# Gate and up weights of the experts as chunks of one matrix with 8 KB rows

## The edit

Gate and up chunk j now holds four k of one matrix: chunk 0 is gate k 0 to 3, chunk 1 up k 0 to 3, chunk 2 gate k 4 to 7, chunk 3 up k 4 to 7. Each comes in one transfer whose rows are 8 KB, and PE uses the chunks in that order. A chunk is still 128 x 2048 elements and used by twelve matmuls.

```diff
+    def of(self, j):
+        return j % 2, j // 2
+
     def part(self, buf, j):
 
         if j in self.GU:
-            return buf[:, 0:2, 2 * j * DE:2 * (j + 1) * DE]
+            m, q = self.of(j)
+            return buf[:, m, 4 * q * DE:4 * (q + 1) * DE]
         return buf[:, self.DOWN, 2 * (j - self.DN[0]) * D:2 * (j - self.DN[0] + 1) * D]
 
     def load(self, sp, e, j):
 
         if j in self.GU:
-            for m, w in ((self.GATE, self.d["w_gate"]), (self.UP, self.d["w_up"])):
-                src = w.rearrange("e (p k) n -> e p (k n)", p=P)[bass.ds(e, 1), :, 2 * j * DE:2 * (j + 1) * DE]
-                sp.dma_start(self.raw[:, m, 2 * j * DE:2 * (j + 1) * DE], src.rearrange("a p n -> p (a n)")).then_inc(self.loaded[j], 16)
+            m, q = self.of(j)
+            w = self.d["w_up"] if m == self.UP else self.d["w_gate"]
+            src = w.rearrange("e (p k) n -> e p (k n)", p=P)[bass.ds(e, 1), :, 4 * q * DE:4 * (q + 1) * DE]
+            sp.dma_start(self.part(self.raw, j), src.rearrange("a p n -> p (a n)")).then_inc(self.loaded[j], 16)
...
     def split_hi(self, act, i, j):
-        act.wait_ge(self.loaded[j], (32 if j in self.GU else 16) * (i + 1))
+        act.wait_ge(self.loaded[j], 16 * (i + 1))
...
                 for j in GU:
                     pe.wait_ge(lo[j], i + 1)
-                    for k in (2 * j, 2 * j + 1):
-                        x = (xTh[:, k, :], xTl[:, k, :])
-                        for out, m in ((G, GATE), (U, UP)):
-                            cols = slice(k * DE, (k + 1) * DE)
-                            mm = product(pe, out, x, (Wh[:, m, cols], Wl[:, m, cols]), k == 0, k == KD - 1)
+                    m, q = X.of(j)
+                    for k in range(4 * q, 4 * q + 4):
+                        cols = slice(k * DE, (k + 1) * DE)
+                        mm = product(pe, U if m == UP else G, (xTh[:, k, :], xTl[:, k, :]), (Wh[:, m, cols], Wl[:, m, cols]),
+                                     k == 0, k == KD - 1)
                     mm.then_inc(used[j], 1)
```

## The computation

```python
def expert_block(args):
    xb, e = args
    return (jax.nn.silu(xb @ w_gate[e]) * (xb @ w_up[e])) @ w_down[e]

ys = lax.map(expert_block, (xs, block_e)).reshape(n_rows, d)
return jnp.zeros((t, d), hf.dtype).at[row_tok].add(ys * row_w[:, None])
```

## Where the time went without the edit

| | |
|---|---|
| time, median of 3 runs | 1552.27 us (1550.93 to 1560.89) |
| span of the profiled execution | 1547.7 us |
| PE busy | 1291.4 us, 83% |
| PE weight load busy | 1040.4 us, 67% |
| VectorE busy | 880.8 us, 57% |
| ScalarE busy | 687.4 us, 44% |
| GpSimd busy | 513.9 us, 33% |
| DMA packets, bytes | 76930, 270.02 MB |
| weight transfers, gate / up / down | 128 / 128 / 64, of 512 / 512 / 1024 KB |
| their median time from issue to landing | 6.8 / 8.3 / 11.5 us |

### Its profile

How to read it: one execution, slowest core, us unless ns; L and a number is a source line. 1 busy time by engine, 2 the same in 40 slices (tenths; PEclk the granted TensorE clock), 3 DMA queues, 4 the chain that set the end, 5 groups by cost and what they waited for, 6 DMA issues and landing times. The chain is left out here.

```text
span 1547.7 us, 18439 instructions
## 1 busy us (share of the span) xinstructions
PE 1291.4 (83%) x6280; PEld 1040.4 (67%) x6280; DVE 880.8 (57%) x1070; ACT 687.4 (44%) x792; POOL 513.9 (33%) x407
## 2 busy tenths in 40 slices
PE   5899999994799995889608888898888889888884
PEld 3677777783688884778506766676676677666663
DVE  4233333445444443446545877767678876777772
ACT  4233333444433331311125655565665655665551
POOL 1211111101224332011334454555453444544351
PEclk9899999997899996899758999999999999999997
DMA  6000000006212111653136888887898788889862
GB/s 233 0 22 21 21 22 21 7 8 212 89 35 69 35 42 36 229 216 121 55 126 222 297 306 296 318 278 289 313 337 297 281 306 291 297 312 341 305 215 59
DMA packets 76930, 270.02 MB, mean 174 GB/s; under 512 B 16960, under 2 KB 18896, under 8 KB 68688
## 3 DMA queue, kind: packets, MB, share of 16 engines
q1 hardware_dynamic: 67152, 252.53, 44.7%
q0 software_dynamic: 9728, 16.82, 4.3%
HBM read 256.42 MB, written 29.65 MB: 185 GB/s over the span
## 5 line engine op out<-in xcount | busy, mean ns | idle before, releaser
L1629 DVE TENSOR_TENSOR expert_l<-weights_raw,expert_h 128x2048 fp32r<-128x2048 f32 x159 | 417.1, 2652 | 110.2 <-ACT expert_h L1625 110.2
L1625 ACT ACTIVATE expert_h<-weights_raw 128x2048 fp32r<-128x2048 f32 x192 | 368.0, 1919 | 191.4 <-PE pair L100 132.8
L98 PE MATMUL pair<-expert_h,e_xth 128*128 128x512 f32 x512 | 212.8, 416 | 42.1 <-DVE e_xtl L1848 42.1
L100 PE MATMUL pair<-expert_h,e_xtl 128*128 128x512 f32 x512 | 208.2, 407 | 0.0
L99 PE MATMUL pair<-expert_l,e_xth 128*128 128x512 f32 x512 | 208.2, 407 | 0.0
L1629 POOL TENSOR_TENSOR expert_l<-weights_raw,expert_h 128x2048 fp32r<-128x2048 f32 x33 | 157.1, 4760 | 24.3 <-ACT expert_h L1625 24.3
L98 PEld LDWEIGHTS pair<-expert_h,e_xth 128*128 128x128 f32 x512 | 100.5, 196 | 73.8 <-issue 42.4
L1724 POOL DMA_INDIRECT out_dram<-e_y,e_ix_y x32 | 85.2, 2664 | 146.9 <-DVE e_y L1859 141.2
L1789 PE MATMUL pair<-e_ident,e_xg 128*128 128x128 f32 x256 | 39.8, 303 | 97.3 <-DMA e_xg<-hn_dram,e_ix 56.7
L100 PEld LDWEIGHTS pair<-expert_h,e_xtl 128*128 128x128 f32 x512 | 99.4, 194 | 24.4
L99 PEld LDWEIGHTS pair<-expert_l,e_xth 128*128 128x128 f32 x512 | 100.1, 196 | 21.7
(11 more groups left out here) (275 smaller groups left out, 2508.2 us busy)
## 6 DMA issues: line engine op xcount, KB each, us to landing
weights_raw<-w_gate_dram SPq DMA_DIRECT2D x128, 512.0 KB, 6.8
weights_raw<-w_up_dram SPq DMA_DIRECT2D x128, 512.0 KB, 8.3
weights_raw<-w_down_dram SPq DMA_DIRECT2D x64, 1024.0 KB, 11.5
a_raw<-w_in_dram SPq DMA_DIRECT2D x8, 768.0 KB, 5.5
weights_raw<-w_in_dram SPq DMA_DIRECT2D x8, 640.0 KB, 5.6
a_x<-x_dram SPq DMA_DIRECT2D x8, 512.0 KB, 3.5
b_x<-x_dram SPq DMA_DIRECT2D x8, 512.0 KB, 3.4
weights_raw<-w_out_dram SPq DMA_DIRECT2D x8, 512.0 KB, 3.5
```

The source lines that it names most:

```text
L98: pe.matmul(out, ah, bh, start=first, stop=False, skip_group_check=True)
L100: return pe.matmul(out, al, bh, start=False, stop=last, skip_group_check=True)
L1625: act.activation(self.part(self.h, j), self.part(self.raw, j), ACT.Copy).then_inc(self.hi[j], 1)
L1629: eng.tensor_tensor(self.part(self.l, j), self.part(self.raw, j), self.part(self.h, j).bitcast(F32), ALU.subtract).then_inc(self.lo[j], 1)
```

## Measured

The edit cost 2.2% of the run time.

The kernel with the change took 1589.61 us, the kernel before 1552.84 us, both medians of four runs. The ratio over all the runs is 1.0223 with a 95% interval of 1.0196 to 1.0249 (the two medians alone give 1.0237). It is slower by 2.2%, 37 us.

What follows compares the result with a forecast made beforehand. Two chains of side-by-side transfers, not PE, were taken to bound the block. A faster reload saving 16 us, less some 7 us on the output add, made 9 us net: 1543 us, range 1508 to 1572.

Steps and rivals of the forecast that it cites:

- PE is not what paces the block, transfers that run side by side do.: Expert stage: a block takes about 22 us, PE's matmuls leave 10 to 15% idle, and side-by-side transfers form the waits.
- Weights in 8 KB rows arrive faster.: Weight queue: 8 KB gate and up rows would bring the 3.1 MB reload in 7.0 us instead of 8.5.
- The estimate of 36 us of an engine per MB for 8 KB rows: Weight queue: DMA engine time per MB, from 43.0 us with two thirds 4 KB rows and 46.6 with 4 KB alone.
- The 8.5 us for the reload of 3.1 MB: SyncE's reload of chunks 1 to 3 before the change, expected to fall to 7.0 us.
- A faster reload is worth 1.0 us in two blocks, 16 us in all.: Reload in the expert stage: 0.6 us from faster rows plus 0.4 from three fewer issues, about 0.5 per block over 32.
- two loops of one length: Expert stage: reload, splits and output add, 44.1 us for two blocks; or the next rows' gather, a loop of 22.8 us.
- the gather's loop of 22.8 us: Expert stage: the gather of the next rows, 10.5 us, closes this loop, one of two ways of the waits.
- The longer packets give back 0.7 us in two blocks, 7 us in all, by the output add alone, and the gather pays nothing.: Output add: four rows per engine each wait 0.18 us more, some 7 us where on the chain; gather's loop gains less.
- The 0.18 us more per packet: DMA engines: extra wait of each output-add row behind a weight packet twice as long.
- The strongest way to end slower: Every block: gather and output rows queue behind longer packets, 1 us per block, 1582 us; slower by over 1% had 0.22.

## Afterwards

### Why the prediction was wrong

The prediction was 1543 us, 9 us faster, in a range of 1508 to 1572; the kernel took 1589.61 us, slower by 2.2% and outside the range.

The main cause: GpSimd's gather of the next block's rows and its output add share the 16 DMA engines with the weights, and an engine takes one packet from either queue in turn. With gate and up in 8 KB rows a row of theirs always waits behind a packet of 309 ns, where before about half stood behind one of 159 ns. The gather reached PE 11.66 us after its issue instead of 10.41, and this transfer was in the loop that set the block: 22.43 us before, 23.90 after. What shows it: the new chunks in single 1 MB transfers but 4 KB packets took 1554.8 us (0.999 of before); the 8 KB rows with the gather and output add taken out of the loop took 1448.6 us against 1452.0 us for the old rows under the same order.

Point by point:

- **"PE is not what paces the block, transfers that run side by side do."** Right. PE was 83% busy in both kernels.
- **Weights in 8 KB rows arrive faster.** Right in direction: in the 6.6 us of one block in which the reload runs without GpSimd's packets, DMA moved 392 GB/s instead of 299, and ScalarE's 46.1 us of waits for weights went to none. The estimate of 36 us of an engine per MB for 8 KB rows was too good: from 880 to 1480 us the weight queue took 41.1 us per MB (67.5% of 9600 us for 157.72 MB), against 42.9 before. The 8.5 us for the reload of 3.1 MB was also worked out with the 43.0 of mixed rows, though these chunks came in 4 KB rows alone; at the 46.6 us per MB read for such rows (46.5 when worked out again) it would have been 9.2.
- **A faster reload is worth 1.0 us in two blocks, 16 us in all.** This step failed, and not for the size of the saving: from the first issue of the reload behind GpSimd's split to the landing of its last chunk the median went from 12.9 to 10.1 us (21 and 19 reloads, 1000 to 1450 us), 1.6 us of it by fewer issues, where 0.4 was assumed. I read the chain of waits as two loops of one length, and took the saving of one as the kernel's. A block takes as long as its longest loop: shortening the reload could give nothing while the gather's loop of 22.8 us stood beside it, and that loop had now got longer. The runs show little gain from faster weights: 3.4 us, 0.2%, once the gather was off the loop, and 5 us, 0.3%, with gate and up in 8 KB rows and down in 4 KB rows, where the gather landed sooner too.
- **The longer packets give back 0.7 us in two blocks, 7 us in all, by the output add alone, and the gather pays nothing.** This is the term that cost most: 0.35 us per block was assumed, and the gather took 1.25 us per block more and the whole block 1.47, which is 41.1 us over 28 blocks. The mechanism, rows that wait behind longer packets, was right; the term left the gather out and counted too few packets. I counted four rows per engine. But the two transfers together have 288 packets in every block, 18 per engine, since skipped rows too have a packet each, of 4 or 8 bytes, and the gather is queued behind the output add: all 288 moved between the gather's issue and its landing. 18 turns at 0.15 us more, of which about half stood behind a 4 KB packet before, is 1.3 us per block as an estimate; 1.25 was measured. (The 0.18 us more per packet did not fit the prediction's own rates either: 46.6 and 36 us per MB would give 0.10; the packets showed 0.15.)
- **The strongest way to end slower**, gather and output rows behind longer packets in every block, 1 us each and 1582 us in all (1 us in each of 32 blocks would be 1584), is what happened, for the reason given; the prediction had it as a rival and not in its sum. It came to 1.25 us on the gather and 0.2 us net on PE, which idles longer before the transposes and runs more of them slowly.

One more thing spoke for the right answer before the run: between 800 and 840 us, where DMA had pauses, the three gathers of the kernel before landed in a median of 6.8 us, and 10.5 us in the full stream. So up to some 4 us of each were spent waiting in the stream, behind weight packets, of which the change made those of gate and up twice as long, and behind the rows of the output add, which those three gathers did not have ahead of them either. How the 4 us divide was not measured.

The Trainium skill, DMA: Bandwidth & Descriptors, in the part on queues, rings and completion order, says that an engine goes round between its queue rows and drains a whole packet of some 9 to 17 descriptors from one before it switches. The trace agrees that the engines take turns, but not that the gather and the weights do so in such groups: the most frequent distance between the starts of two gathered rows is 0.46 us with 8 KB rows everywhere (about 159 + 309 ns) and 0.31 us where all weights come in 4 KB rows (about 159 + 159 ns), one row of each queue in turn. And with 1 MB per gate or up transfer in both cases, 64 KB per engine, the kernel with 4 KB packets did not lose what the one with 8 KB packets lost. Here the measurement decides.

### What to carry to other kernels

Where a small transfer with many rows is waited for and shares the DMA engines with a bulk stream, the time it spends waiting behind the stream is about its number of packets per engine times the length of the stream's packets. Rows that are skipped count as packets too. Long rows raised the stream's rate a little here (41.1 against 42.9 us of an engine per MB) and this latency with it, so first take the small transfer off the loop, by issuing it earlier and by letting nothing stand behind its landing, and only then lengthen the rows. And when the chain of waits changes between two loops of nearly one length, a saving in one is worth little until the other is shorter too, while a cost in the longer one is paid in full: here 1.25 us on the gather made the block 1.47 us longer.

### What the runs showed that I had not expected

- Two transfers of 64 partitions instead of one of 128, at the same 8 KB rows: 606 ns per packet instead of 309, 203 GB/s at 92% busy engines, and 1848 us. The Trainium skill, SBUF — State Buffer, in the part on issuing two DMAs to hit both halves, says that only one transfer over all 128 partitions reaches all 16 ports, and that two transfers on the two halves hardly add up; the trace agrees, with half the rate.
- Shorter was not better without end: with all weights in 4 KB rows the gather landed in 8.4 us, and the kernel took 1.0% longer than before. VectorE had one split of over 3 us in every block there (26 of 132, against 17 of 133 before and none with the 8 KB rows), each beside GpSimd's split. In one block of the kernel before, VectorE's split took 6.55 us (2.29 us at the median) where it began 0.13 us behind GpSimd's of 4.54 us. The Trainium skill, SBUF — State Buffer, under its terms, says that VectorE and GpSimd lock a shared port pair for a whole instruction and that the other blocks; the 6.55 us is close to 4.5 + 2.3 less the 0.13, as that would give.
- The order of GpSimd's four steps was worth 6.8% against the kernel before, and 6.5% with the old rows: with the split and the gather no longer behind the landing of the output add, a block takes about 18.9 us (two starts in the chain of waits, 1128.80 and 1147.72 us), PE is busy over 97% of the time, and its granted clock stays at 1.00 where it was 0.93 with the change and 0.97 before (900 to 1300 us).
